# Projections of a core's own rows: three fp32r products of split operands replaced by one fp32 product of the operands as they are loaded

## The chip, the cores and the metric

One Trainium2 chip, all 8 cores. Every core runs the same program on its own rows; nothing is exchanged between them. The time is that of the slowest core in microseconds of the device; the kernel before took 348.85 us (median of 3 runs, 348.09 to 351.0).

Inside a core work TensorE (PE), VectorE (DVE), ScalarE (ACT), GpSimd (POOL) and SyncE (SP), each with a queue of its own that runs in order, and 16 DMA engines that SP and POOL hand transfers to. Engines wait for each other by semaphores.

## The reference

One layer on 2048 rows of 1024 values. All names below are of this cut.

```python
proj = jnp.einsum('bld,dc->blc', x, w_in)                       # 2048 x 2756 columns
qa, ka, va, ga, qi, ki, wi, qb, kb, vb, gb = jnp.split(proj, offsets, axis=-1)
# group A: an indexer scores all keys, each query keeps the best 256
dots = jnp.einsum('bqhd,bsd->bqhs', qi_blk, ki)
score = jnp.einsum('bqh,bqhs->bqs', w_blk * idx_scale, jax.nn.relu(dots))
_, idx = lax.top_k(jnp.where(visible, score, -jnp.inf), 256)
# attention of 8 heads over the kept keys, ALiBi over the distance, softmax, times silu(ga)
# group B: window of 128 keys, 8 heads, sinks, ALiBi, softmax, times silu(gb)
y = jnp.concatenate([ya * jax.nn.silu(ga), yb * jax.nn.silu(gb)], axis=-1)
out = layer_norm(ALPHA * x + jnp.einsum('blc,cd->bld', y, w_out))
```

The choice of the 256 keys depends on small differences between scores, so the kernel carries the low part of every operand of the projections along.

## The kernel before

Each core owns 4 chunks of 64 query rows (256 rows, two pairs of 128), so the work of all cores is alike. It computes `ki`, `ka` and `va` for all 2048 keys by itself, and everything else for its own rows.

**Split products.** Most matmuls take operands of type `float32r`, whose mantissa is cut. So an operand is split: ScalarE rounds it to a high part (`round_x`, `round_w`, ...), VectorE or GpSimd subtracts that from the whole to get a low part (`split_x`, `split_w`), and TensorE adds three products, high by high, high by low, low by high. `products` (line 910) issues them.

**Projections.** `keys(c)` and `vals(c)` work on the x chunk c (256 rows, 8 chunks), and 24 and 16 matmuls long they fill a piece of PSUM that ScalarE empties. `own(i)` is a tile of 128 columns of w for the core's own rows: tiles 2 and 3 are `qi`, 4 and 5 (`KB`, `VB`) are 512 wide since they take the chunk before too, 6 to 9 `qb`, 10 to 13 `qa`, 14 to 17 `gb`, 18 to 21 `ga`. Each is 8 contraction steps by 3 products = 24 matmuls, with `xw` (the own rows, transposed) as the moving operand. From tile 6 on, two PSUM banks alternate, so tile i waits until tile i-2 has been read out by ScalarE and VectorE. `weigh` is the same for the 4 columns `wi`.

**Where the parts of w come from.** For tiles 2 and 3 ScalarE rounds and VectorE subtracts. For the 18 tiles from 4 on, w is loaded twice: `load_w` on SP's queue brings it whole, `load_w_hi` on GpSimd's queue brings it again with the rounding in the transfer, and GpSimd's `split_w` (line 635) subtracts. There are 5 slots for w; a load waits for the tile that used the slot before. `xw` is loaded whole, rounded by ScalarE and split by GpSimd (`split_xw`).

**Top 256.** `sum` (line 1275) adds up the scores in 24 steps as the `dots` come, `sortable` turns them into 32-bit keys, and a bisection of 32 steps finds each row's 256th key: `count` (line 1308 on VectorE for pair 1, 128x2048; line 832 on ScalarE for pair 0, 128x1024), `test`, `move`. Between its steps VectorE does the low parts, the window logits (`bias_b`, lines 1383 and 1385) and the gates. Then `select` makes the mask (line 1341), `scan` and `scan_max` find each head's largest logit, and `logits`, `exp_a`, `values` run attention A. `project_*`, residual and norm end it.

**Order.** Each engine's order is a written-out table (`GPSIMD_ORDER` and its like) that `run` works off word by word; the words are the functions named here, each word taking the next index. So which piece stands ahead of which on an engine is fixed, and only semaphores decide when it starts.

Of the kernel before, what the change touches and what calls it, by code (L numbers as in the profile page):

```python
# [208 lines left out]
count relu*2 hi_ka leave_va relu*2 count hi_kb count*3 hi_va*2 count leave_vb count hi_va hi_qb count*2 hi_qb count*2
hi_qb*2 count hi_va count*2 exp_b hi_qa count exp_b hi_qa count*2 place_vb copy_b count hi_qa count hi_qa exp_b  # L210
count*2 copy_b count silu_b count exp_b count silu_b count silu_b count silu_b count copy_b count*2 silu_a copy_b
count*2 round_yb above silu_a*3 exp_a*4 leave_a exp_a*7 above exp_a leave_a round_ya exp_a*15 leave_a exp_a*13 leave_a
"""
TENSOR_ORDER = """
warm_up*6 keys vals keys*2 vals weigh vals own*2 keys vals turn_wi keys dots*2 vals dots*2 keys dots vals dots keys
dots*2 keys vals dots*2 vals dots*2 own*2 turn_va*2 own turn_va own*2 keep_warm turn_va own*2 window*2 turn_b own
turn_vb keep_warm own turn_b window own window mix_b own*2 turn_b own*2 mix_b own turn_b mix_b own mix_b scan own*2
scan*7 turn_max logits*2 values logits values logits*2 values*2 logits*2 turn_sum values logits*2 values logits*2
values*2 spread project_b values*2 scan project_b*2 values logits values scan turn_sum scan project_b spread scan
project_b*3 scan*2 project_b scan project_b*2 scan project_b scan project_b scan*2 project_b*2 scan project_a scan  # L220
project_a scan project_a scan project_b scan project_b project_a*3 turn_max project_lo logits project_a logits*3
project_a values project_lo logits*2 values logits values logits values*2 logits values logits values logits values
logits*2 values*3 logits*2 values logits values logits values logits values turn_sum logits*2 values*4 spread logits*2
values logits*2 values logits*2 values*2 logits values*2 logits values*3 turn_sum spread project_a*6 project_lo
# [3 lines left out]
split_x split_w split_wi split_w split_x*2 low_ki split_w*2 low_ka low_qi*2 split_x low_ki low_ka sum*2 split_x sum*2
sortable low_ka sum begin sum*3 low_ki test0 move0 low_ki test0 move0 sum*2 low_ka sum*2 sortable begin test0 move0
count test1 test0 move0 low_kb move1 test0 move0 count test1 low_va test0 move1 move0 count test0 test1 move0 move1  # L230
count test0 low_va test1 low_qb move1 move0 count test0 test1 move1 move0 count test0 move0 test1 low_qb move1 count
test0 test1 move0 move1 count test0 test1 move0 low_qb move1 low_qb test0 move0 count test0 test1 move1 move0 bias_b
test0 count share_b test1 move0 move1 low_va count bias_b test0 low_va move0 low_qa begin low_qa test1 move1 test0
move0 count share_b test1 test0 move1 move0 count test0 test1 move0 bias_b move1 count low_qa test1 test0 move1 move0
count test0 test1 move0 share_b bias_b test0 move1 low_qa move0 count test0 test1 move1 move0 begin test0 share_b
move0 count test0 test1 move0 move1 count test1 test0 move0 move1 count gate_b test0 test1 move0 move1 gate_b test0
# [1401 lines left out]
```

## Time and profile before

| what | value |
|---|---|
| runs | 348.85 us median (348.09, 348.85, 351.0) |
| the profiled execution | 352.43 us, span of its slowest core 350.7 us |
| cores of that execution | 340.9 to 350.7 us |
| PE busy | 284.5 us (81%) |
| DVE busy | 280.6 us (80%) |
| ACT busy | 169.9 us (48%) |
| POOL busy | 159.2 us (45%) |
| DMA | 47.87 MB, mean 137 GB/s |

The profile is of one execution and its slowest core, core 0. Busy time is the union of an engine's instructions; matmuls are pipelined, so consecutive ones overlap, and their pace is read from the starts of neighbours, not from their durations. An idle time is put down to what ended it. An fp32 matmul is recorded as two instructions.

### The profile page before, as it was taken

What the parts mean: (1) busy time and instruction counts of PE and PEld (TensorE: products, weight loads), DVE (VectorE), ACT (ScalarE), POOL (GpSimd) and SP (SyncE); (2) the same over time, 40 slices, a digit from 0 to 9 for tenths busy, and PEclk for the clock granted to TensorE, in tenths of its full rate; (3) what the DMA queues carried; (4) which work ended last, traced back from release to release, by engine and by line L of the source; (5) the groups of instructions that cost most, each with busy time, mean ns of one, the idle gap of its engine ahead of it and who ended that gap; (6) DMA issues with size and microseconds to landing.
All of it is one profiled execution on the core that took longest, in us unless ns stands there. A gap on an engine that the chain in (4) does not pass through costs nothing.

```text
span 350.7 us, 4685 instructions; the slowest of 8 cores (340.9 to 350.7 us)
## 1 busy us (share of the span) xinstructions
PE 284.5 (81%) x1692; PEld 231.4 (66%) x1692; DVE 280.6 (80%) x483; ACT 169.9 (48%) x298; POOL 159.2 (45%) x115
## 2 busy tenths in 40 slices
PE   8779999798979587796285875895697999999781
PEld 8679988787869487796284853453365777666460
DVE  0356168978999969989978989998969788988575
ACT  1347486778455646878655601554100018777200
POOL 3005498145037507357507505693468004776311
PEclk9989999999998966989679987898858999999858
DMA  7999876400767721949593099110054000000011
GB/s 191 286 317 176 309 230 228 168 3 6 233 203 277 257 104 32 268 134 311 165 286 127 3 269 341 58 50 2 0 179 120 0 3 1 0 0 2 0 62 60
DMA packets 12678, 47.87 MB, mean 137 GB/s; under 512 B 2512, under 2 KB 2512, under 8 KB 10992
## 3 DMA queue, kind: packets, MB, share of 16 engines
q1 hardware_dynamic: 7936, 29.12, 25.7%
q0 software_dynamic: 4720, 18.45, 18.4%
q8 instruction: 14, 0.23, 0.3%
q14 instruction: 8, 0.07, 0.1%
HBM read 47.56 MB, written 1.05 MB: 139 GB/s over the span
## 4 chain that ended last, share of the span: by engine, by line
PE 37%; DVE 19%; issue 14%; DMA 12%; POOL 8%; ACT 7%; SPq 1%; POOLq 0%; DVEq 0%; ACTq 0%
PE psum L910 14%; PE psum L1172 6%; DMA va_mix_whole<-w_va 5%; DVE mask L1308 4%; DVE score L1275 3%; DMA x_lo_whole<-x_parts 3%; DMA late_w_hi<-w_tiles 3%; PE psum L1108 3%; PE psum L1109 2%; PE psum L1110 2%; POOL w_lo L635 2%; POOL prob_lo L665 2%; ACT mask L832 2%; DMA w_hi<-w_tiles 2%; PE psum L1134 2%
## 5 line engine op out<-in xcount | busy, mean ns | idle before, releaser
L1308 DVE TENSOR_SCALAR_CACHE_REDUCE mask<-key,level 128x2048 bf16<-128x2048 int16 (+1 forms) x32 | 74.9, 2342 | 0.5
L910 PE MATMUL psum<-xw_hi,w_hi 128*128 128x256 f32 (+1 forms) x112 | 37.8, 338 | 15.1 <-ACT gate_b L796 6.5
L832 ACT ACTIVATE mask<-key,level 128x1024 bf16<-128x1024 int16 (+1 forms) x32 | 36.7, 1148 | 24.8 <-DVE level L1321 24.0
L910 PE MATMUL psum<-xw_hi,w_lo 128*128 128x256 f32 (+1 forms) x112 | 36.9, 330 | 0.0
L910 PE MATMUL psum<-xw_lo,w_hi 128*128 128x256 f32 (+1 forms) x112 | 36.9, 330 | 0.0
L910 PEld LDWEIGHTS psum<-xw_hi,w_hi 128*128 128x128 f32 x112 | 25.1, 224 | 16.5 <-issue 15.8
L865 ACT ACTIVATE prob_hi<-psum 128x512 fp32r<-128x512 f32 x28 | 16.7, 598 | 29.1 <-PE psum L1110 25.7
L635 POOL TENSOR_TENSOR w_lo<-w_lo_whole,w_hi 128x1024 fp32r<-128x1024 f32 x12 | 28.5, 2379 | 4.8 <-DMA w_hi<-w_tiles 4.7
L910 PE MATMUL psum<-ka_ext,qa_ext 128*128 128x512 f32 x48 | 21.2, 471 | 6.1 <-DVE row_top L1419 2.8
L1232 DVE TENSOR_TENSOR x_lo<-x_lo_whole,x_hi 128x2048 fp32r<-128x2048 f32 x5 | 14.7, 2962 | 13.8 <-ACT x_hi L712 13.8
L910 PEld LDWEIGHTS psum<-xw_lo,w_hi 128*128 128x128 f32 x112 | 25.1, 224 | 0.7
L910 PEld LDWEIGHTS psum<-xw_hi,w_lo 128*128 128x128 f32 x112 | 25.1, 224 | 0.6
L665 POOL TENSOR_TENSOR prob_lo<-prob,prob_hi 128x512 fp32r<-128x512 f32 x12 | 16.8, 1409 | 16.8 <-ACT prob_hi L873 16.8
L1109 PE MATMUL psum<-qa_mix,ka_mix 128*128 128x512 f32 x40 | 24.2, 605 | 0.0
L635 POOL TENSOR_TENSOR x_lo<-x_lo_whole,x_hi 128x2048 fp32r<-128x2048 f32 x3 | 15.4, 5145 | 15.4 <-ACT x_hi L712 15.4
L635 POOL TENSOR_TENSOR late_w_lo<-late_w_lo_whole,late_w_hi 128x1024 fp32r<-128x1024 f32 x6 | 14.2, 2368 | 16.5 <-DMA late_w_hi<-w_tiles 16.5
L1439 DVE TENSOR_TENSOR prob_lo<-psum,prob_hi 128x512 fp32r<-128x512 f32 x28 | 18.7, 685 | 3.4 <-ACT psum L866 3.3
L635 POOL TENSOR_TENSOR wo_lo_begin<-wo_lo_begin_whole,wo_hi 128x1024 fp32r<-128x1024 f32 x6 | 15.2, 2532 | 13.6 <-DMA wo_hi<-w_out 13.6
L910 PE MATMUL psum<-x_hi,kk_hi 128*128 128x256 f32 x64 | 18.5, 289 | 3.2 <-DVE kk_lo L1223 2.6
L872 ACT ACTIVATE prob<-psum 128x512 f32<-128x512 f32 x12 | 7.2, 597 | 28.0 <-PE psum L1112 24.1
L1108 PE MATMUL psum<-heads,mask 128*128 128x512 bf16 x40 | 16.2, 406 | 4.0 <-DVE qa_ext L1434 2.7
L910 PEld LDWEIGHTS psum<-ka_ext,qa_ext 128*128 128x128 f32 x48 | 10.2, 217 | 13.2 <-DVE row_top L1419 5.0
(210 smaller groups left out, 880.3 us busy)
## 6 DMA issues: line engine op xcount, KB each, us to landing
x_lo_whole<-x_parts SPq DMA_DIRECT2D x8, 1024.0 KB, 7.8
w_lo_whole<-w_tiles SPq DMA_DIRECT2D x14, 512.0 KB, 6.4
w_hi<-w_tiles POOLq DMA_DIRECT2D x12, 512.0 KB, 5.3
wo_hi<-w_out POOLq DMA_DIRECT2D x8, 512.0 KB, 4.6
late_w_lo_whole<-w_tiles SPq DMA_DIRECT2D x6, 512.0 KB, 5.4
late_w_hi<-w_tiles POOLq DMA_DIRECT2D x6, 512.0 KB, 7.2
wo_lo_begin_whole<-w_out SPq DMA_DIRECT2D x6, 512.0 KB, 11.9
xw_lo_whole<-x_windows SPq DMA_DIRECT2D x2, 1024.0 KB, 11.1
```

Of the source, the lines that this page charges most:

```text
L635: return g.tensor_tensor(lo, whole, hi.bitcast(F32), ALU.subtract)
L665: g.tensor_tensor(prob_lo[:, u % 4, :], prob[:, u % 3, :], prob_hi[:, u % 4, :].bitcast(F32), ALU.subtract).then_inc(a_low[1], 1)
L832: nc.scalar.activation(mask[:, columns(0)], keys, ACT.Sign, scale=-1.0, bias=u, accum_out=tests[:, 0, 0:1]).then_inc(counted[0], 1)
L865: nc.scalar.activation(prob_hi_u, logits, ACT.Exp, scale=HD ** -0.5)
L910: last = pe.matmul(o, a, b, start=(n == 0), stop=(n == len(triples) - 1))
L1108: pe.matmul(o, both, heads[:, s % 2, :], start=True, stop=False)
L1109: pe.matmul(o, ka_mix[:, ks], qa_mix[:, s // 2, :, rows], start=False, stop=False)
L1172: return pe.matmul(psum[:, 4 + 2 * p + m, :], y[:, k % 4, rows], w[:, cols], **flags)
L1232: v.tensor_tensor(lo, whole, hi.bitcast(F32), ALU.subtract).then_inc(x_lo_ok[0], 1)
L1275: v.scalar_tensor_tensor(o, psum[:, 4 + h, :], wi[:, p, h:h + 1], o if h else mask[:, c:c + 512], ALU.mult, ALU.add).then_inc(sum_step, 1)
L1308: v.tensor_scalar(mask[:, columns(1)], keys, u, None, ALU.is_ge, ALU.add, accum_out=tests[:, 0, 1:2]).then_inc(counted[1], 1)
L1439: v.tensor_tensor(prob_lo[:, u % 4, :], psum[:, logits_bank(s, u), :], prob_hi[:, u % 4, :].bitcast(F32), ALU.subtract).then_inc(a_low[0], 1)
```

## The change

All projections of the own rows (`own`, 20 tiles, and `weigh`) take w and `xw` as they were loaded, in fp32: 8 matmuls where there were 24. With that go the second load of 18 tiles of w (`load_w_hi`), their subtraction on GpSimd, the rounding and splitting of `xw` (twice), of w's tiles 2 and 3 and of `wi`, and the buffers for the parts. `keys` and `vals` still use split operands. `own` now waits for the landing of w itself. The loads on SP's queue stand in the same order as before. The tables of the other four engines were made anew; of them the diff shows GpSimd's.

```diff
 GPSIMD_ORDER = """
-constants load_w_hi constants split_xw split_x load_w_hi split_w split_x load_w_hi split_w*2 split_x split_xw
-constants load_w_hi*2 split_w load_w_hi split_w load_w_hi split_w load_w_hi split_w load_w_hi split_w load_w_hi
...
+constants*2 split_x*3 constants level_b constants level_b constants level_b*2 constants split_yb load_wo_hi*2
...
-                with ExitStack() as late:
-                    late_w_hi = sb(late, "late_w_hi", [P, W_SLOTS - EARLY_SLOTS, KT, P], F32R)
-                xw_hi = sb(first, "xw_hi", [P, 2, KT, OWN], F32R)
...
+                xw = sb(first, "xw", [P, 2, KT, OWN], F32)
+                w_own = sb(first, "w_own", [P, W_SLOTS, KT, P], F32)
...
-            def load_w_hi(i):
-
-                if w_before(i):
-                    pool.wait_ge(own_mm, own_count(w_before(i)))
-                pool.dma_start(w_places(i)[0], w_tiles[i - 1]).then_inc(w_hi_in[w_slot(i)], 16)
-
-            def split_w(i):
-                pool.wait_ge(*w_arrival(i))
-                pool.wait_ge(w_hi_in[w_slot(i)], 16 * w_loads(i, KB))
-                subtract(*w_places(i)).then_inc(w_lo_ok[1], 1)
...
             def own(i):
-                n = w_count(i)
-                pe.wait_ge(w_lo_ok[n[0]], n[1])
+                pe.wait_ge(*w_arrival(i))
                 if i == QI:
-                    pe.wait_ge(xw_lo_ok, 1)
+                    pe.wait_ge(xw_in[1], 16)
                 elif i == KB:
-                    pe.wait_ge(xw_lo_ok, 2)
+                    pe.wait_ge(xw_in[0], 16)
...
-                x = [t[:, 0 if wide else 1:2, :, :] for t in (xw_hi, xw_lo)]
                 products(psum[:, bank, 0:2 * OWN if wide else OWN],
-                         [(w[a][:, k, :], x[b][:, :, k, :]) for k in range(KT) for a, b in ((0, 0), (0, 1), (1, 0))]) \
-                    .then_inc(own_mm, 1)
+                         [(w[:, k, :], xw[:, 0 if wide else 1:2, k, :]) for k in range(KT)]).then_inc(own_mm, 1)
...
-                pe.wait_ge(wi_lo_ok, 1)
-                pe.wait_ge(xw_lo_ok, 1)
-                products(psum[0:IH, 6, 0:OWN],
-                         [(w[:, k, :], x[:, 1, k, :]) for k in range(KT)
-                          for x, w in ((xw_hi, wi_hi), (xw_hi, wi_lo), (xw_lo, wi_hi))]).then_inc(wi_mm, 1)
+                pe.wait_ge(wi_in, 16)
+                pe.wait_ge(xw_in[1], 16)
+                products(psum[0:IH, 6, 0:OWN], [(wi_raw[:, k, :], xw[:, 1, k, :]) for k in range(KT)]).then_inc(wi_mm, 1)
```

**TensorE before the first scores.** Before, `weigh` stood behind the second `vals`, and the two `qi` tiles behind the third (the rows of `keys` are left out; `ident` is the transposition of `wi` that `dots` waits for):

```order
L950 MATMUL psum<-x_hi,va_mix 128x256 x7
L910 MATMUL psum<-xw_hi,wi_hi 4x256 [waits xw_lo_ok,wi_lo_ok]
...
L946 MATMUL psum<-x_hi,va_mix 128x256
L948 MATMUL psum<-x_lo,va_mix 64x256 x8
L950 MATMUL psum<-x_hi,va_mix 128x256 x7
L910 MATMUL psum<-xw_hi,w_hi 128x256 [waits xw_lo_ok,early_w_lo_ok]
...
L910 MATMUL psum<-xw_hi,w_hi 128x256 [waits early_w_lo_ok]
```

Now:

```order
L870 MATMUL psum<-xw,w_own 128x256 [waits xw_in1,w_in0]
L870 MATMUL psum<-xw,w_own 128x256 x7
L870 MATMUL psum<-xw,w_own 128x256 [waits w_in1]
L870 MATMUL psum<-xw,w_own 128x256 x7
L906 MATMUL psum<-x_hi,va_mix 128x256
L908 MATMUL psum<-x_lo,va_mix 64x256 x8
L910 MATMUL psum<-x_hi,va_mix 128x256 x7
L870 MATMUL psum<-xw,wi_raw 4x256 [waits xw_in1,wi_in]
L870 MATMUL psum<-xw,wi_raw 4x256 x7
L870 MATMUL psum<-x_hi,kk_hi 128x256 [waits x_lo_ok_pool]
```

The two tiles moved ahead of the third `vals` and of `weigh`. Further on, the first `dots` moved ahead of the fifth `keys`: before, the table has `turn_wi keys dots*2`, now `turn_wi dots keys dots`.

**GpSimd, the same stretch.** Before, a load, the split of `xw` and splits of w stood around the three `split_x` (`x_lo`):

```order
L650 DMA w_hi<-w_tiles 128x1024
L623 DMA mask<-c_seen 128x3072 [waits x_hi_ok]
L635 ISA
L635 TENSOR_TENSOR xw_lo<-xw_lo_whole,xw_hi 128x2048 [waits x_hi_ok]
L635 TENSOR_TENSOR x_lo<-x_lo_whole,x_hi 128x2048 [waits x_hi_ok]
L650 DMA w_hi<-w_tiles 128x1024 [waits own_mm]
L635 TENSOR_TENSOR w_lo<-w_lo_whole,w_hi 128x1024 [waits w_hi_in2,w_in2]
L635 TENSOR_TENSOR x_lo<-x_lo_whole,x_hi 128x2048 [waits x_hi_ok]
L650 DMA w_hi<-w_tiles 128x1024 [waits own_mm]
```

Now:

```order
L603 DMA mask<-c_seen 128x3072 [waits x_hi_ok]
L615 ISA
L615 TENSOR_TENSOR x_lo<-x_lo_whole,x_hi 128x2048 [waits x_hi_ok] x3
L608 DMA bias_b<-c_bias 128x1024 [waits vals_mm,dots_mm]
L608 DMA ka_ext<-c_key_rows 64x2048
L623 TENSOR_TENSOR prob_b<-prob_b,share_b 128x4x128 [waits b_share]
```

Only the three splits of x are left there.

**TensorE around the first window logits** (`kb_hi,qb_mix`). Before, tile 10, the first of `qa`, stood ahead of them, here by its last row:

```order
L910 MATMUL psum<-xw_hi,w_lo 128x256
L910 MATMUL psum<-kb_hi,qb_mix 128x128 [waits sum_step,kb_lo_ok,qb_lo_ok]
L910 MATMUL psum<-kb_lo,qb_mix 128x128
L910 MATMUL psum<-kb_hi,qb_mix 128x128
L910 MATMUL psum<-kb_lo,qb_mix 128x128
```

Now tile 10 stands behind the first window:

```order
L870 MATMUL psum<-xw,w_own 128x256 [waits qb_lo_ok,w_in4]
L870 MATMUL psum<-xw,w_own 128x256 x7
L870 MATMUL psum<-kb_hi,qb_mix 128x128 [waits sum_step,kb_lo_ok,qb_lo_ok]
...
L870 MATMUL psum<-kb_lo,qb_mix 128x128
L870 MATMUL psum<-xw,w_own 128x256 [waits qb_lo_ok,w_in0]
L870 MATMUL psum<-xw,w_own 128x256 x7
```

The tile ahead of the window is tile 9, which the window needs itself.

## Rows read from the trace of the kernel before

**Rows 1.** Stages of core 0: length; busy PE, PEld, DVE, ACT, POOL; clock, DMA, GB/s.
```profile
15.00:55.00 40.00, 34.81 (x267) 33.22 (x268) 20.27 (x19) 22.36 (x27) 19.44 (x7) 0.96 0.91 269
55.00:93.00 38.00, 34.23 (x211) 29.72 (x210) 34.33 (x42) 27.65 (x35) 15.72 (x8) 1.00 0.33 103
93.00:202.00 109.00, 80.78 (x572) 75.13 (x570) 100.55 (x235) 68.43 (x148) 52.24 (x39) 0.86 0.57 182
254.00:351.00 97.00, 83.59 (x328) 57.87 (x326) 75.30 (x122) 31.85 (x60) 42.59 (x31) 0.87 0.12 39
```

**Rows 2.** Spans of cores: the slowest and the fastest.
```profile
core 0: 350.7 us, clock 0.893
core 6: 340.9 us, clock 0.913
```

**Rows 3.** The chain of waits up to the first score sum: start, us, what.
```profile
3.44 15.84 DMA va_mix_whole<-w_va
26.23 12.04 DMA x_lo_whole<-x_parts
40.28 4.62 POOL x_lo L635
55.25 0.76 DVE score L1275
```

**Rows 4.** Timeline of PE, split tiles: two at 256 columns, two at 512.
```profile
142.94 0.28 PE L910 MATMUL psum<-xw_hi,w_hi 128*128 128x256 f32 x1
143.06 0.28 PE L910 MATMUL psum<-xw_lo,w_hi 128*128 128x256 f32 x1
...
85.49 0.39 PE L910 MATMUL psum<-xw_hi,w_hi 128*128 128x512 f32 x1
85.72 0.39 PE L910 MATMUL psum<-xw_lo,w_hi 128*128 128x512 f32 x1
```

**Rows 5.** Timeline of PE: tile 10, its first and eighth step.
```profile
122.78 0.55 PE L910 MATMUL psum<-xw_hi,w_hi 128*128 128x256 f32 x1 [3.57 <-DVE qb_mix L1364]
...
127.39 0.41 PE L910 MATMUL psum<-xw_hi,w_hi 128*128 128x256 f32 x1
```

**Rows 6.** Timeline of PE: fp32 matmuls (L1167, L1055) and their successors.
```profile
314.72 1.07 PE L1167 MATMUL psum<-shares,ones 128*64 128x512 f32 x2
315.72 0.39 PE L1108 MATMUL psum<-heads,mask 128*128 128x512 bf16 x1
...
154.33 0.65 PE L1055 MATMUL psum<-turned_b,vb 128*64 128x256 f32 x4
154.91 0.39 PE L910 MATMUL psum<-xw_hi,late_w_hi 128*128 128x256 f32 x1
```

**Rows 7.** Transfers: timeline of POOL, stage 0 to 20, issues on the page.
```profile
3.69 0.58 POOL L650 DMA_DIRECT2D w_hi<-w_tiles  x1
...
0.00:20.00 20.00, 16.27 (x214) 16.16 (x215) 3.43 (x2) 4.84 (x5) 3.41 (x14) 1.00 0.90 250
...
w_hi<-w_tiles POOLq DMA_DIRECT2D x12, 512.0 KB, 5.3
```

**Rows 8.** Timelines of DVE and POOL: the same subtraction alone and beside GpSimd's.
```profile
22.59 4.49 DVE L1232 TENSOR_TENSOR x_lo<-x_lo_whole,x_hi 128x2048 fp32r<-128x2048 f32 x2
58.35 4.47 DVE L1232 TENSOR_TENSOR x_lo<-x_lo_whole,x_hi 128x2048 fp32r<-128x2048 f32 x1
...
58.27 2.40 POOL L635 TENSOR_TENSOR w_lo<-w_lo_whole,w_hi 128x1024 fp32r<-128x1024 f32 x1 [0.82 <-DMA w_hi<-w_tiles]
```

**Rows 9.** Waits of DVE (93 to 215) and of PE (93 to 203): total, times, longest.
```profile
DVE minus_b L1383 <- PE psum L910: 2.5, 1, 2.5
...
PE psum L910 <- POOL late_w_lo L635: 2.6, 1, 2.6
```

**Rows 10.** Timeline of DVE: the first count of pair 1, the mask of pair 0.
```profile
93.49 2.34 DVE L1308 TENSOR_SCALAR_CACHE_REDUCE mask<-key,level 128x2048 bf16<-128x2048 int16 x1
...
201.01 0.75 DVE L1341 TENSOR_SCALAR mask<-dist,level 128x1024 bf16<-128x1024 f32 x1
```

More of the change, by code:

```diff
@@ L209 @@
[L209 to L212, printed above, removed]
+round_x round_w*2 round_x*2 hi_ki hi_ka hi_qi round_x hi_qi round_x wi_rows leave_va hi_ka leave_wi hi_ki round_x
@@ new lines @@
+relu*2 round_x relu*3 round_x relu hi_ki hi_ka relu count leave_va relu leave_va hi_ki count relu*2 hi_ka relu*2
+leave_va count hi_kb count*3 hi_va*2 leave_vb count*2 hi_qb count hi_qb count hi_qb count hi_va count hi_qb count*3
+exp_b hi_va hi_qa count hi_qa copy_b count*2 place_vb exp_b hi_qa count*2 hi_qa count exp_b count copy_b count silu_b
+count silu_b exp_b count silu_b count*2 silu_b count*2 copy_b count copy_b silu_a count*2 round_yb above silu_a*3
+exp_a*6 leave_a exp_a*5 above exp_a leave_a round_ya exp_a*15 leave_a exp_a*13 leave_a
@@ L213 @@
 """
 TENSOR_ORDER = """
[L215 to L224, printed above, removed]
@@ L225 @@
-project_a*2 project_lo
+warm_up*6 keys vals keys vals keys own*2 vals weigh keys vals turn_wi dots keys dots vals dots*2 keys dots vals dots
+keys dots*2 keys dots vals dots vals dots*2 own turn_va*2 own*3 turn_va own*2 window own turn_va keep_warm own turn_b
+turn_vb window*2 own*2 window turn_b own mix_b keep_warm own turn_b own*2 mix_b own turn_b mix_b own mix_b own scan*2
+own scan*6 turn_max logits*3 values*2 logits values logits*2 values*3 logits*2 turn_sum values logits*3 project_b
+values spread values scan project_b values project_b values logits scan values turn_sum scan project_b spread
@@ L226 @@
+turn_sum spread project_a*5 project_lo project_a*3 project_lo
 """
 VECTOR_ORDER = """
[L228 to L236, printed above, removed]
@@ L242 @@
-join_a low_a add_a low_a add_a low_a share_a low_a add_a low_a add_a gate_a low_a*2 add_a low_a add_a low_a*3 add_a
-low_a add_a low_a add_a join_a share_a gate_a split_ya norm residual*2 norm
+split_x split_w*2 split_x*2 low_qi low_ki split_x low_qi low_ka low_ki sum*2 split_x sum low_ka sum sortable sum*2
+low_ka begin sum test0 move0 low_ki sum test0 low_ki sum move0 sum*3 sortable begin count test1 low_ka test0 move0
+move1 low_kb test0 move0 test0 move0 count test0 test1 move0 move1 low_va count test0 move0 test1 low_va move1 count
@@ L403, in core_kernel @@
         const_in = [sem(f"const_in{i}") for i in range(4)]
-        w_hi_in = [sem(f"w_hi_in{i}") for i in range(W_SLOTS)]
         wo_hi_in = [sem(f"wo_hi_in{k}") for k in range(KT)]
@@ L512, in w_places @@
             slot = w_slot(i)
-            if slot < EARLY_SLOTS:
-                return tuple(t[:, slot, :, :] for t in (w_hi, w_lo, w_lo_whole))
-            return tuple(t[:, slot - EARLY_SLOTS, :, :] for t in (late_w_hi, late_w_lo, late_w_lo_whole))
+            return w_own[:, slot, :, :]
         def w_arrival(i):
@@ L893, in _ @@
             run(SCALAR_ORDER, {
-                "round_w": (round_w, each(KB)), "round_wi": (round_wi, ONCE), "round_x": (round_x, each(N_X)),
+                "round_w": (round_w, each(QI)),
+                "round_x": (round_x, [(m,) for m in range(N_X) if X_ITEMS[m][0] == "x"]),
                 "hi_ki": (hi_ki, each(GROUPS)), "hi_ka": (hi_ka, each(GROUPS)), "leave_va": (leave_va, each(GROUPS)),
```

76 lines of the change are left out of this document (31 added, 45 removed).

## The prediction

> **What bounds the kernel now.** I read the stages first [rows 1]: busy time of each engine over its length, and what the clock and the transfers did there. There are three regimes on core 0. Until 55 us no engine is full; transfers run at 269 GB/s and 91% of the DMA engines' time, and the chain of waits [rows 3] goes through a landing (`va`, 15.84 us after its issue at 3.44), another (x chunk 3, 12.04 us from 26.23), GpSimd's subtraction for it (4.62 us) and reaches the first score sum on VectorE at 55.25. From 55 to 93 VectorE (34.3 of 38 us) and TensorE (34.2) are both nearly full. From 93 to 202, the bisection, VectorE is the bound: 100.6 of 109 us, while TensorE stands idle for 28 us, at a mean granted clock of 0.86, and GpSimd is busy for 52 us, mostly with splits of w. What comes after the mask of pair 0, written at 201 [rows 10], is not touched by the change but for its start.
>
> So the 18 loads and subtractions that disappear are worth nothing as busy time of GpSimd. They count where they delay a landing, slow VectorE or hold up a tile that VectorE then waits for.
>
> **What it costs: TensorE.** A split tile of 256 columns runs 24 matmuls at a pace of 0.12 us (142.94 to 143.06) [rows 4]: 2.88 us at the full clock of 2.4 GHz. At the half clock of 1.2 GHz seven steps took 127.39 - 122.78 = 4.61 us [rows 5], so a tile 5.3 us. No row shows an fp32 tile of this shape. The nearest are [rows 6]: an fp32 matmul of 512 columns, two records, with 1.00 us to its successor's start, so 0.50 us for 256 columns and 4.0 us for eight; and four records of 256 columns in 0.58 us (154.33 to 154.91), which are two matmuls on different halves of the output that can run beside each other, so 0.29 us each at least, 2.3 us for eight. The first is one isolated matmul whose fill and weight load are in the 1.00, so eight in a row should be somewhat below it. A split matmul's pace for 512 columns is 0.23 us (85.49 to 85.72) [rows 4]; four such streams would be 0.92 us, and 0.46 for half the columns, 3.6 us per tile. I take 3.6, with 2.3 and 4.0 as ends. Per tile that is 0.7 us more.
>
> Of the Trainium skill, "FP8 and Floating Point Precision", section "TensorE Precision Notes", speaks against the change: it gives true FP32 four passes through the array, high and low parts in all pairings, where the kernel's splitting does with three. By four passes against three a tile would be 2.88 x 4/3 = 3.84 us, an estimate from that page and the pace, and the 20 tiles would add some 4 us more to TensorE than I count.
>
> The sum for TensorE: 18 narrow tiles x 0.7 = 12.6 us; the two wide ones 16 x 0.46 = 7.4 in place of 24 x 0.23 = 5.5, 1.9 each; `weigh` 3.6 in place of 2.9, 0.7. Of the 17 us, 2 x 0.7 + 0.7 = 2.1 lie before the first scores, and 11.2 + 3.8 = 15 lie behind them in the bisection. There 28 us stand idle [rows 1], so 13 are left, more if the clock is kept up better: the 81 us of busy time there were done at 0.86. I cost the 15 us at nothing. The cover is the idle time of TensorE; where it is gone, every further microsecond delays a `scan`, `window` or low part that VectorE waits for.
>
> **What it gives before 93 us.** The first `load_w_hi` was issued at 3.69 and brought 512 KB in a stage that moved 250 GB/s [rows 7]: 2.1 us of transfer time ahead of or beside the landing of `va`. I take 1.5 for the first `vals`, between 0 (had it been served behind) and 2.1. TensorE's work from there to the first `dots` was 4 `keys`, 3 `vals`, `weigh` and 2 tiles, 96 + 48 + 24 + 48 = 216 matmuls x 0.12 = 25.9 us; now, with `dots` ahead of the fifth `keys`, it is 120 matmuls (14.4 us), 7.2 for the tiles and 3.6 for `weigh`, 25.2 us. So the first score comes 1.5 + 0.7 = 2.2 us earlier, at about 53. Counted with the postponed `keys` (2.9 us), TensorE is no further on than before (1.5 gained by the landing, 2.1 spent).
>
> VectorE gains more. Its subtraction for an x chunk takes 2.25 us (two in 4.49), but 4.47 us at 58.35, beside GpSimd's split of w from 58.27 to 60.67 [rows 8]. That split is gone: 2.2 us. The two splits of w on VectorE lay in its idle time and give nothing; nor do the roundings of ScalarE, which had landings to wait for. VectorE could thus begin the bisection 2.2 + 2.2 = 4.4 us earlier, while TensorE on its own order would be some 0 earlier and has 3.8 us of idle time between 55 and 93 to give up. Between 0.3 and 4.4 I take 2.8.
>
> **What it gives in the bisection.** VectorE's own work is the same. Of its waits the longest single one is 2.5 us, for the first window logits [rows 9]. They stood behind tile 10, which had itself waited 3.57 us for VectorE and then ran at the half clock [rows 5]. In the new order tile 10 is behind the window, so this wait goes. TensorE's wait of 2.6 us for `late_w_lo` goes too, but it delays a `ga` tile that nobody needs yet: nothing. What is late next is a `test` that waits for ScalarE's count, which none of this touches. I take 2.5, between -2 (the longer tiles give it back) and 5.
>
> **The sum.** 2.8 + 2.5 = 5.3 us of 352.4 for the profiled execution. That one lies 3.6 us above the median of the runs; the same 5.3 us from 348.85 gives 343.5.
>
> **Rivals.**
>
> *A, gains before 93 and gives back in the bisection.* With 15 us more work TensorE hands tiles on later, two banks alternate, and VectorE's fixed order has no other work to put in front of a late low part. For it: TensorE has 28 us of idle time but in pieces that are tied to the evacuation of a bank. Against: the order is made anew, and the pieces are where a longer tile would fall. With 2.8 us won before 93 and 2 to 4 lost after, the time is 348 to 350, no difference.
>
> *B, slower: TensorE becomes the bound of the bisection.* Its place is the stretch from tile 6 to the first `scan`. If the fp32 tile costs 4.0 us at the full clock and twice that at the half, and half of the tiles fall on the half clock, the 16 narrow tiles take 8 x 4.0 + 8 x 8.0 = 96 us against 8 x 2.9 + 8 x 5.3 = 66 before: 30 more, above the 28 that are idle, and only some 20 of those can be used where the work is due. That is 10 us late, less 4 from before 93 and the window: about 355. It decides from some 20 us of added work on; at 15 it does not happen. Against it: longer runs of TensorE have kept the clock at 1.00 from 55 to 93 [rows 1], so fewer tiles should fall on the half clock, not more.
>
> *C, faster than forecast.* Cores differ by 10 us [rows 2] though their work is alike, so the slowest has stalls that the fastest has not. If loads that land alone and tiles that wait for no GpSimd take the slowest core half-way to the fastest, 5 us come on top: 338.
>
> *D, a tile of 3.9 us*, just under the upper row [rows 6]. TensorE then has 15 + 16 x 0.3 = 20 us more to do in the bisection, at the point where B begins to decide, and loses some 3 us there: 346.5 to 347. Four passes, as the page above has them, would come out here.
>
> That the work isn't removed is no case: in GpSimd's order the loads and splits are gone.
>
> **Numbers.** A measurement of this kernel tells about 1% (3.5 us) from no change: faster is below 345.4, slower above 352.3. My case has 0.48 and covers 341 to 346.5, of which 0.42 lies below 345.4 and 0.06 in the 1%. A has 0.19, all within 1% but for 0.01 slower. D has 0.06, within 1%. B has 0.13, of which 0.11 is slower. C has 0.14, all faster. That makes faster 0.56, within 1% 0.32, slower 0.12. The range must keep 8 in 10: from 338, the middle of C, which leaves 0.07 below, to 351, which leaves 0.13 with B above.
>
> **What would show it.** An fp32 tile's sixteen records at a pace of 0.22 us, 3.6 us per tile at the full clock. The first score sum (line 1275 before) near 53, its x subtractions all at 2.3 us, and VectorE's first count near 90.5 rather than 93.5 [rows 10]. No wait of 2.5 us for the first window. TensorE's busy time in the bisection up by about 15 us, its clock above 0.86 there. The mask of pair 0 near 196, and the stretch from there to the end as long as before, 149 us. The prediction is wrong if VectorE's waits for TensorE in the bisection exceed 5 us in sum (A or B), if the tile is above 4 us at the full clock, or if the stretch after the mask changes by more than 2 us, for which I have no term.

## The result, and the profile after

The changed kernel takes 351.8 us in the median of 20 runs, the kernel before 350.3 us in 20 runs beside them; the ratio of the two is 1.0045 (95% interval 1.0027 to 1.0062). Forecast were 343.5 us and a range up to 351. So the outcome is no difference beyond 1%, to the slower side, and just outside the range. (Executions in which one die ran over 1% longer than the other at a lower granted clock, or that took over 1.5% more than the fastest of their kernel, are left out of all ratios: 3 of 100 of the kernel before, but 4 of 20 of the changed kernel, 8 of 12 of e1_guard, 9 of 12 of e3_old_order and 11 of 15 of e6_old_guards, so that over all their executions the last three take 351.4, 353.3 and 350.4 us in the median, for a reason that no run here shows.)

The stages of core 0 of the profiled execution (350.86 us), with the columns of [rows 1]:

```profile
15.00:55.00 40.00, 36.23 (x251) 32.04 (x250) 15.55 (x17) 20.06 (x24) 9.04 (x3) 1.00 0.77 237
55.00:93.00 38.00, 33.29 (x176) 26.22 (x175) 33.24 (x39) 22.45 (x29) 6.34 (x4) 0.91 0.26 84
93.00:202.00 109.00, 90.15 (x445) 72.26 (x443) 99.16 (x235) 69.66 (x151) 9.62 (x10) 0.92 0.34 111
254.00:351.00 97.00, 79.61 (x312) 54.54 (x316) 77.12 (x122) 31.68 (x59) 41.49 (x31) 0.87 0.12 39
```

The change did what it says: GpSimd's busy time falls from 52.2 to 9.6 us in the bisection and its transfers from 182 to 111 GB/s; TensorE's busy time grows by 9.4 us there, at a clock of 0.92 in place of 0.86. VectorE stays the bound (99.2 of 109 us).

The first score sum and the count and mask that answer to [rows 10], from VectorE's timeline on core 0:

```profile
51.92 0.75 DVE L1226 SCALAR_TENSOR_TENSOR score<-psum,wi,mask 128x512 f32<-128x512 f32 x1 [1.47 <-ACT psum L725]
...
94.03 2.35 DVE L1259 TENSOR_SCALAR_CACHE_REDUCE mask<-key,level 128x2048 bf16<-128x2048 int16 x1
...
200.63 0.75 DVE L1292 TENSOR_SCALAR mask<-dist,level 128x1024 bf16<-128x1024 f32 x1
```

The first score is 3.3 us earlier than in [rows 3], the first count 0.5 us later than in [rows 10]. So 3.9 us are lost between the two. The spans of the cores, which in one execution do work that is alike, say that this isn't so everywhere:

```profile
core 0: 349.1 us, clock 0.916
core 1: 340.8 us, clock 0.928
...
core 3: 340.5 us, clock 0.928
...
core 5: 338.4 us, clock 0.928
...
core 7: 347.1 us, clock 0.922
```

Cores 1, 3 and 5 start the first count at 88.0 to 88.8 us, the other five at 92.8 to 94.5, and nothing lies between. What differs is one operation, the last step of `sortable(0)`, which copies the upper halves of pair 0's sortable scores into 16-bit keys. VectorE's and GpSimd's timelines of core 0, then of core 1:

```profile
62.77 1.23 DVE L1237 TENSOR_TENSOR score<-score,dist 128x1024 int32<-128x1024 int32 x1
64.03 5.06 DVE L1238 COPY key<-score 128x1024 int16<-128x1024 int16 x1
69.13 0.75 DVE L1226 SCALAR_TENSOR_TENSOR score<-psum,wi,mask 128x512 f32<-128x512 f32 x1
...
63.98 4.56 POOL L615 TENSOR_TENSOR x_lo<-x_lo_whole,x_hi 128x2048 fp32r<-128x2048 f32 x1 [8.29 <-ACT x_hi L675]
```
```profile
64.28 0.69 DVE L1238 COPY key<-score 128x1024 int16<-128x1024 int16 x1
65.01 0.75 DVE L1226 SCALAR_TENSOR_TENSOR score<-psum,wi,mask 128x512 f32<-128x512 f32 x1
...
64.84 4.61 POOL L615 TENSOR_TENSOR x_lo<-x_lo_whole,x_hi 128x2048 fp32r<-128x2048 f32 x1 [8.89 <-ACT x_hi L675]
```

On core 0 GpSimd's subtraction for x chunk 7 began 0.05 us ahead of the copy, and the copy of 0.69 us ended only after it, 4.37 us late; so on all five late cores, with 0.05 to 0.07 us between the two starts. On core 1 GpSimd came when the copy was nearly done, and the score sums that ran beside it kept their 0.75 us. On core 3 it came only 0.03 us behind the copy's start, and there GpSimd is the one that is held, 5.14 us against 4.56:

```profile
63.48 0.69 DVE L1238 COPY key<-score 128x1024 int16<-128x1024 int16 x1
...
63.51 5.14 POOL L615 TENSOR_TENSOR x_lo<-x_lo_whole,x_hi 128x2048 fp32r<-128x2048 f32 x1 [8.35 <-ACT x_hi L675]
```

So it is the order of the two starts that decides, and less than 0.1 us lies between both outcomes. The Trainium skill, "SBUF — State Buffer", section "SBUF: two separate sides", has this as a lock on a pair of ports that VectorE and GpSimd share: of a GpSimd instruction and a VectorE one that needs the shared pair too, whichever starts first has it for its whole length and the other is blocked. The rows of cores 0 and 3 agree.

In the kernel before, GpSimd's subtraction on core 0 began 0.02 us after the copy had ended, 0.71 us behind its start, and the copy was free:

```profile
67.93 0.69 DVE L1287 COPY key<-score 128x1024 int16<-128x1024 int16 x1
...
68.64 4.60 POOL L635 TENSOR_TENSOR x_lo<-x_lo_whole,x_hi 128x2048 fp32r<-128x2048 f32 x1 [7.97 <-ACT x_hi L712]
```

On its cores 2, 3, 4, 6 and 7 the start lay 2.4 us behind. GpSimd starts 0.07 to 0.08 us after ScalarE's rounding of the chunk (`x_hi`) has ended, so what moved is that rounding against the copy.

What follows on TensorE of core 0 (timeline): it stands idle for 4.12 us, waiting for the score sums, and restarts at a pace of 0.43 us for 512 columns at a granted clock of 0.50, against 0.23 at the full one [rows 4]:

```profile
66.41 0.28 PE L870 MATMUL psum<-x_hi,kk_lo 128*128 128x256 f32 x1
70.81 0.77 PE L870 MATMUL psum<-ki_hi,qi_mix 128*128 128x512 f32 x1 [4.12 <-DVE score L1226]
71.38 0.63 PE L870 MATMUL psum<-ki_lo,qi_mix 128*128 128x512 f32 x1
71.81 0.63 PE L870 MATMUL psum<-ki_hi,qi_mix 128*128 128x512 f32 x1
```

The fp32 tiles, from TensorE's timeline: two narrow tiles from 30.10 to 36.82, `weigh`, a wide tile from 86.24 to 93.11, all at a granted clock of 1.00, and one narrow tile at a mean granted clock of 0.61:

```profile
30.10 7.07 PE L870 MATMUL psum<-xw,w_own 128*128 128x256 f32 x32
36.82 0.47 PE L906 MATMUL psum<-x_hi,va_mix 128*128 128x256 f32 x1
...
86.24 7.03 PE L870 MATMUL psum<-xw,w_own 128*128 128x512 f32 x16
93.11 1.11 PE L971 MATMUL psum<-halves,va_both 128*128 128x64 f32 x9
...
128.88 5.98 PE L870 MATMUL psum<-xw,w_own 128*128 128x256 f32 x16
```

At the full clock that is 3.36 us for a narrow tile, 0.21 us for each of its sixteen records. And VectorE's waits from 93 to 202, where [rows 9] had the window's 2.5 us:

```profile
DVE tests L1266 <- ACT mask L791: 3.5, 3, 1.9
DVE yt L1353 <- PE psum L1010: 1.9, 2, 1.0
DVE values_mix L1202 <- ACT values_mix L675: 1.7, 1, 1.7
```

VectorE itself works less in the bisection than before. From the first count to the mask of pair 0 it is busy for 98.1 us before and 97.0 after in the mean of the cores (99.2 and 97.0 on core 0). GpSimd's splits of w no longer hold it up, as they did this operation on core 0, before (with the split beside it) and after:

```profile
164.00 2.90 DVE L1295 TENSOR_SCALAR dist<-key,level 128x2048 f32<-128x2048 int16 x1
163.43 2.39 POOL L635 TENSOR_TENSOR w_lo<-w_lo_whole,w_hi 128x1024 fp32r<-128x1024 f32 x1 [0.81 <-DMA w_hi<-w_tiles]
...
164.97 1.28 DVE L1246 TENSOR_SCALAR dist<-key,level 128x2048 f32<-128x2048 int16 x1
```

Its idle time there grew, from 7.0 to 9.3 us. The means over the eight cores separate the stretches (us; spans and starts as in the rows above):

| | first score | first count | count to mask of pair 0 | mask to the end |
|---|---|---|---|---|
| before | 54.4 | 91.6 | 105.0 | 148.7 |
| after | 51.7 | 91.7 | 106.4 | 146.0 |

Three things have to be explained: the copy (+4.4 on five cores), the bisection (+1.3) and what lies behind it, the tail (-2.7); and of each, whether the computation brings it or the new order.

### The profile page after: what moved, and what is told of

It is laid out like the page before. It is cut to its first block, busy times and chain, and to the rows that moved or that the text cites. A ratio compares the mean times of both kernels' runs of the same rounds, so it can differ in the third digit from the quotient of the medians.

```text
span 349.1 us, 4279 instructions; the slowest of 8 cores (338.4 to 349.1 us)
## 1 busy us (share of the span) xinstructions
PE 291.3 (83%) x1518; PEld 220.1 (63%) x1524; DVE 277.7 (80%) x480; ACT 164.3 (47%) x293; POOL 96.6 (28%) x77
## 4 chain that ended last, share of the span: by engine, by line
DVE 44%; PE 36%; issue 7%; ACT 5%; DMA 4%; POOL 1%; SPq 1%; POOLq 0%; DVEq 0%; ACTq 0%
PE psum L870 20%; DVE mask L1259 15%; PE psum L1127 5%; DMA va_mix_whole<-w_va 4%; DVE score L1226 3%; DVE level L1272 2%; DVE score L1290 2%; DVE key L1238 2%; PE psum L1122 2%; PE psum L1064 1%; DVE tests L1266 1%; ACT mask L791 1%; DVE x_lo L1183 1%; DVE dist L1291 1%; PE psum L1065 1%
## 5 line engine op out<-in xcount | busy, mean ns | idle before, releaser
L870 PE MATMUL psum<-xw,w_own 128*128 128x256 f32 (+1 forms) x320 | 85.6, 427 | 6.4 <-DVE qb_mix L1315 3.1
L870 PEld LDWEIGHTS psum<-xw,w_own 128*128 128x128 f32 x320 | 64.3, 204 | 24.8 <-issue 15.9
L623 POOL TENSOR_TENSOR prob_b<-prob_b,share_b 128x512 f32<-128x512 f32 x4 | 4.1, 1035 | 88.8 <-DVE share_b L1346 88.8
L1183 DVE TENSOR_TENSOR x_lo<-x_lo_whole,x_hi 128x2048 fp32r<-128x2048 f32 x5 | 12.1, 2437 | 13.5 <-ACT x_hi L675 13.5
L870 PE MATMUL psum<-x_lo,kk_hi 128*128 128x256 f32 x64 | 18.3, 287 | 0.0
L870 PE MATMUL psum<-x_hi,kk_lo 128*128 128x256 f32 x64 | 18.2, 285 | 0.0
L675 ACT ACTIVATE x_hi<-x_lo_whole 128x2048 fp32r<-128x2048 f32 x8 | 15.3, 1910 | 5.2 <-DMA x_lo_whole<-x_parts 5.1
L725 ACT ACTIVATE psum<-psum 128x1024 f32<-128x1024 f32 x12 | 12.1, 1008 | 11.9 <-PE psum L870 11.8
L876 PE MATMUL psum<-ones 128*64 128x64 f32 x256 | 16.7, 231 | 1.1 <-POOL minus_half L595 1.1
L876 PEld LDWEIGHTS psum<-ones 128*64 128x64 f32 x256 | 16.5, 147 | 1.3 <-POOL minus_half L595 1.1
```

The source lines that it names most:

```text
L675: return nc.scalar.activation(dst, src, ACT.Copy, **kw)
L870: last = pe.matmul(o, a, b, start=(n == 0), stop=(n == len(triples) - 1))
L876: pe.matmul(psum[0:HD, 7, 0:HD], ones[:, :], ones[:, :], start=True, stop=True)
L1183: v.tensor_tensor(lo, whole, hi.bitcast(F32), ALU.subtract).then_inc(x_lo_ok[0], 1)
```

## The experiments

My theory was that the copy is the loss that counts, since the slowest core is practically always one that meets GpSimd; that the bisection's growth is the order's; and that the shorter tail is a meeting of the same kind that has gone. The rivals stand in each expectation.

**e1_guard.** GpSimd's subtraction for chunk 7 is held until the copy has run (`prep` counts the steps of `sortable`, and the copy is the third).

```
 def split_x(m):
     pool.wait_ge(x_hi_ok, X_ITEMS[m][1] + 1)
+    if X_ITEMS[m] == ("x", 7):
+        pool.wait_ge(prep, 3)
```

> The changed kernel; GpSimd's third x_lo subtraction (x chunk 7) now waits until VectorE's copy of pair 0's keys has run. Theory (the copy is held 4.4 us by that subtraction on cores 0, 2, 4, 6, 7, and the slowest core is one of these): the copy takes 0.7 us on all eight cores, the first count starts at 88 to 90 us on all of them (now 88 on three, 93 to 94.5 on five), the slowest core ends 4 us earlier, the time is 346.5 to 348 us (351.8 now), ratio to the kernel before 0.990. Rival 1 (the late first count is TensorE's: half clock after a gap, late chunk 7): the copy gets short but the first count stays at 93 to 94.5 on the five cores, time 351 to 352. Rival 2 (the gain is given back in the bisection's other chains): first count 89, mask within 1 us of now, time 350 to 351.

Ratio to the kernel before 0.993 (0.990 to 0.997). Core 0, VectorE and GpSimd:

```profile
65.45 0.69 DVE L1240 COPY key<-score 128x1024 int16<-128x1024 int16 x1
...
66.30 4.62 POOL L615 TENSOR_TENSOR x_lo<-x_lo_whole,x_hi 128x2048 fp32r<-128x2048 f32 x1 [9.18 <-DVE key L1240]
```

The copy takes 0.69 us on all eight cores, and the first count lies at 89.2 us in the mean, 87.6 to 91.8; cores 0, 3 and 4 are late because their first score already is (53.4 to 54.9). Rivals 1 and 2 fall. The gain of one wait is 1.1% (0.993 against 1.0045), 3.9 us on 350, close to the 4.4 us of the copy. The profiled execution's slowest core is now core 7 with 346.6 us, for a reason that belongs to the tail (below).

**e2_serial.** The opposite: the copy waits for that subtraction on every core (`dve.wait_ge(x_lo_ok[1], 3)` ahead of it).

> The changed kernel; VectorE's copy of pair 0's keys now waits until GpSimd's third x_lo subtraction is done, on every core. Theory (being held by it and waiting for it cost the same): first count at 93 to 94.5 us on all eight cores, cores 1, 3 and 5 grow from spans of 338 to 341 us to 343 to 345, the slowest core and so the time stay within 1 us of 351.8. Rival (another cause makes the five cores late, and the copy is not on the path): cores 1, 3 and 5 keep a first count of 88 to 89 and spans of 338 to 341.

Ratio 1.003 (1.001 to 1.005). The first count lies at 92.8 to 95.0 us on all eight cores, the spans of cores 1, 3 and 5 are 345.2, 345.5 and 345.2 us (340.8, 340.5 and 338.4 in the changed kernel). Core 1 on VectorE:

```profile
67.83 0.69 DVE L1240 COPY key<-score 128x1024 int16<-128x1024 int16 x1 [4.64 <-POOL x_lo L615]
```

So being held and waiting cost the same, and both are on the path: the spans of the three cores grew by 4.4 to 6.8 us.

**e3_old_order and e8_old_again.** The changed computation with the order tables of the kernel before, the removed words struck out, as on GpSimd:

```
-constants load_w_hi constants split_xw split_x load_w_hi split_w split_x load_w_hi split_w*2 split_x split_xw
-constants load_w_hi*2 split_w ...
+constants*2 split_x*3 constants ...
```

> The changed kernel's computation (fp32 tiles of the own rows, no second load, no rounding, no splitting of them) with the instruction order of the kernel before on all engines, the removed items struck out. Theory (the earlier first score is mostly the freed transfers and ScalarE, 0.7 us of it the order; the collision of the key copy hangs on some tenths of a us, not on the computation): first score at 52 to 53 us (51.65 mean now, 54.3 before). If the copy escapes, first count near 89.5, time 347 to 349; if it collides, first count near 94, time 351 to 353. Rival (fp32 tiles themselves cost the time in the bisection): first count to mask 108 us or more against 105 before, time over 351 though the copy escapes.

> e3_old_order once more, for a profile in which no core is held back by its clock. Theory: first score 52 to 53 us, the key copy 0.7 us on all cores, first count to mask 104 to 105.5 us on average (105.0 in the kernel before, 106.4 in the changed one), VectorE's waits for ScalarE's counts 1.5 us against 3.5 to 4.7 in the new order, the window wait of 2 us there again; gate_out's yt products 3 to 4.5 us longer by the meeting with GpSimd as in the kernel before. Rival (fp32 tiles cost the bisection in any order): 106 us or more.

Ratio of e3_old_order 0.991 (0.988 to 0.994), from 3 of its 12 executions; e8_old_again has none. What follows counts the cores whose granted clock was like the changed kernel's: 2 and 3 of e3_old_order, 6 and 7 of e8_old_again (0.92 each), and 0 and 1 of e6_old_guards below (0.93 and 0.94), which has this order too. First score 51.6 to 54.0 us, the copy 0.69 us everywhere (on core 2 of e3_old_order it ended at 63.23, and GpSimd's subtraction began at 64.92), first count 88.5 to 90.8. Count to mask takes 103.8, 105.4, 103.6, 104.2, 103.4 and 101.9 us, 103.7 in the mean: shorter than before (105.0), where the new order has 106.4. VectorE's waits in it, core 2 of e3_old_order:

```profile
DVE minus_b L1334 <- PE psum L870: 2.0, 1, 2.0
DVE tests L1266 <- ACT mask L791: 1.5, 4, 0.7
DVE yt L1353 <- issue: 0.9, 1, 0.9
```

The window's wait is there as before the change. It is the order that took it away, and the order has put 2.0 to 3.1 us more of waiting for ScalarE's counts in its place (3.5 to 4.6 us on the cores of the changed kernel, 1.5 on each of these six, 2.1 in the mean of the kernel before), and further waits for `values_mix` and `yt`. The rival, fp32 tiles that cost the bisection whatever the order, falls as far as the sum goes.

These runs also answer the question of the copy and of the tail. On all 32 cores of the four profiles in the old order (with e6_old_guards and e10_old_half below) GpSimd's subtraction began 2.4 to 2.9 us behind the copy's start: the meeting at the copy comes from the new order, not from the computation. And from the mask to the end the four cores of e3_old_order and e8_old_again take 149.1, 149.8, 148.7 and 149.7 us, as in the kernel before (148.7) and not as in the changed one (146.0): the shorter tail is the new order's too.

**e7_half_tiles and e10_old_half.** Tiles 6 to 21 with four of their eight steps, in the new and in the old order.

```
-[(w[:, k, :], xw[:, 0 if wide else 1:2, k, :]) for k in range(KT)]
+[(w[:, k, :], xw[:, 0 if wide else 1:2, k, :]) for k in range(KT if i < KB + 2 else KT // 2)]
```

> The changed kernel with tiles 6 to 21 of the own rows summed over half of the model dimension (4 of 8 steps; the other half is left out), so TensorE has 16 x 1.75 = 28 us less to do in the bisection. Theory (TensorE's fp32 time is covered there, and the 1.4 us that the bisection grew are waits for ScalarE's counts that the new order sets): first count to mask of pair 0 stays at 105.5 to 106.5 us, VectorE's waits for ScalarE's counts at 3.5 to 4.7 us. Rival (longer fp32 tiles delay ScalarE's copies and so its counts): the stretch falls to 104 us or less and these waits to 2 us or less.

> e3_old_order with tiles 6 to 21 summed over half of the model dimension, as in e7_half_tiles (the other half is left out). Theory (in the old order TensorE's tiles lie in its waits, in the new one 2.9 of 28 us of them come onto the path): first count to mask of pair 0 within 0.7 us of the 104.0 that whole tiles take in this order, and the half tiles of both orders end up alike (103.5 in e7_half_tiles). Rival (tile time is exposed in either order): 101.5 us or less.

In the new order the stretch falls to 102.9 to 104.1 us, 103.4 in the mean, 2.9 less; the waits for ScalarE's counts to 2.6 to 3.6 us. My theory missed: TensorE's time there isn't fully covered. The rival's 104 us or less came, its waits of 2 us or less didn't. In the old order the stretch is 102.1 us (cores 2 to 7, at a granted clock of 0.87 to 0.89; the two others had 0.82 and 0.83), 1.6 less than with whole tiles. Theory had 103.3 or more, the rival 101.5 or less, and it lies between; that both orders would end up alike is wrong too. So some 27 us less of TensorE's work (16 x 1.68, at the full clock) give 2.9 or 1.6 us, 6 to 11% of it, though VectorE is the bound and TensorE idle for 109 - 90 = 19 us with whole tiles.

By which way the time comes back differs, in the mean of the cores. In the new order VectorE waits 1.1 us less for ScalarE's counts (4.2 to 3.1), 0.8 less ahead of `yt` (1.8 to 1.0), and the 0.9 for `values_mix` go. In the old order the waits for the counts stay at 1.5 us, and what goes is 0.7 us for `qa_mix`, a copy of ScalarE, and a gap of 1.1 us ahead of `yt`. That a tile which ends later is copied later by ScalarE, and its count comes after the copy, fits the first and is not shown by itself.

**e4_before_tail.** The kernel before; from the fifth on, GpSimd's subtractions of `w_out` wait for `gate_out(1)`.

```
 def split_wo(k):
+    if k >= 4:
+        pool.wait_ge(a_gated, 2)
```

> The kernel before; GpSimd's subtractions of w_out's rows from the fifth on wait until gate_out(1) has run on VectorE. Theory (2 to 3 us of the change's shorter tail is that gate_out's yt products no longer meet those subtractions): yt products of slot 1 take 1.6 to 2 us together less on every core, mask of pair 0 to the end 146 to 147 us (148.7 mean before), time 347.5 to 348.8 (350.3 before), ratio 0.993 to 0.997. Rival (the shorter tail is the new order of the tail itself): the stretch stays at 148 to 149, ratio 0.999 to 1.001.

Ratio 0.996 (0.994 to 0.998). The products `yt` of slot 1 on core 0, in the kernel before with GpSimd's two subtractions beside them, then in e4_before_tail:

```profile
262.38 3.95 DVE L1483 TENSOR_TENSOR yt<-out_a,share_gate 64x256 f32<-64x256 f32 x2
...
260.74 2.36 POOL L635 TENSOR_TENSOR wo_lo_begin<-wo_lo_begin_whole,wo_hi 128x1024 fp32r<-128x1024 f32 x1 [3.32 <-DMA wo_hi<-w_out]
263.65 2.39 POOL L635 TENSOR_TENSOR wo_lo_begin<-wo_lo_begin_whole,wo_hi 128x1024 fp32r<-128x1024 f32 x1
```
```profile
257.77 0.85 DVE L1485 TENSOR_TENSOR yt<-out_a,share_gate 64x256 f32<-64x256 f32 x2
```

That is 3.1 us less here, and all eight cores now have 0.85 us, where the kernel before had 2.95 to 5.43: more than I expected. Mask to the end is 146.4 us in the mean (148.7 before, 146.0 in the changed kernel). So 2.3 of the 2.7 us by which the change shortened its tail can be had in the kernel before with one wait, and the meeting is enough to explain them. In the changed kernel the two products take 0.85 to 1.56 us on seven cores and 2.99 on core 0. In the old order the meeting is back with the fp32 tiles, 4.1 to 5.3 us on three of the four cores named above. So the new order escapes it, and not always: in e1_guard, which has the new order, four cores meet it with 2.0 to 4.1 us.

**e5_guards and e6_old_guards.** The copy's wait of e1_guard, and two more in the tail, in the new and in the old order, as a version that might beat both kernels: GpSimd's fourth subtraction of `w_out` waits until both masks are written, the sixth until `split_ya(0)` has run. Two of GpSimd's loads stand ahead of the fourth now, and on TensorE the second `spread` ahead of one `project_b`. The waits:

```
 def split_wo(k):
+    if k == 3:
+        pool.wait_ge(mask_ok, PAIRS)
+    if k == 5:
+        pool.wait_ge(ya_lo_ok, 1)
```

> e1_guard, and GpSimd's subtractions of w_out's rows kept off VectorE's operations behind the bisection too: the fourth waits until pair 1's mask is written, the sixth until split_ya(0) has run; two of its loads go ahead of the fourth, and TensorE's second spread goes ahead of one project_b. Theory (these meetings cost 2.0 us in select(1) on nearly every core and 0 to 5 us in gate_out and split_ya, all on VectorE's chain): mask of pair 0 to the end falls by 2 to 4 us, ratio to the kernel before 0.983 to 0.989 (e1_guard 0.993), time 344.5 to 346.5 us. Rival (TensorE or GpSimd, not VectorE, sets that stretch's end, so the time comes back): the operations get short, ratio stays 0.990 to 0.994.

> e3_old_order with the same three guards as e5_guards. Theory (the old order's bisection is 1.5 to 2 us shorter on this computation than the new one's, the meetings cost the same in both): ratio to the kernel before 0.980 to 0.986, 1 to 2 us faster than e5_guards. Rival (the new order's tail or first score makes up for it): e5_guards and this within 0.3% of each other.

Ratios 0.987 (0.982 to 0.992) and 0.984 (0.980 to 0.988). Core 7 shows best what the tail's part is: in e1_guard its operations behind the bisection met GpSimd in four places, of which these are three,

```profile
246.73 3.24 DVE L1294 TENSOR_SCALAR mask<-dist,level 128x2048 bf16<-128x2048 f32 x1
256.54 4.07 DVE L1436 TENSOR_TENSOR yt<-out_a,share_gate 64x256 f32<-64x256 f32 x2
261.80 2.85 DVE L1445 TENSOR_TENSOR ya_lo<-yt,ya_hi 128x512 fp32r<-128x512 f32 x1
```

and in e5_guards these are free (the fourth, `dist` in `select(1)`, takes 3.2 us in both, beside another of GpSimd's operations):

```profile
246.59 1.29 DVE L1298 TENSOR_SCALAR mask<-dist,level 128x2048 bf16<-128x2048 f32 x1
253.77 0.85 DVE L1440 TENSOR_TENSOR yt<-out_a,share_gate 64x256 f32<-64x256 f32 x2
259.24 0.69 DVE L1449 TENSOR_TENSOR ya_lo<-yt,ya_hi 128x512 fp32r<-128x512 f32 x1
```

Its span goes from 346.6 to 339.8 us, and the cores lie within 338.0 and 341.2 us, where they spread over 8.3 us in e1_guard and 10.7 in the changed kernel. Mask to the end is 145.1 us in the mean, 1.1 less than in e1_guard, where 2 to 4 were expected: most cores of that execution had met GpSimd in fewer places than core 7. That e6_old_guards beats e5_guards isn't shown: the intervals overlap, and each rests on 4 executions. Both beat both kernels, by 1.3 to 2.0%.

**e9_spliced.** e5_guards with the new order up to pair 1's first count and the old one behind it.

> e5_guards with its instruction orders cut in two: up to pair 1's first count (on TensorE the last dots, on ScalarE the last relu) the new order, behind it the order of the kernel before. Theory (the new order is worth 0.7 us before the scores and costs 2 us in the bisection, by where it puts TensorE's own tiles and ScalarE's copies against its counts): first count 88 to 89 us, from there to the mask of pair 0 104 us (106.1 in e5_guards), VectorE's waits for ScalarE's counts 1.5 us instead of 3.5 to 4.7, time 342.5 to 344.5 us, ratio to the kernel before 0.977 to 0.983. Rival (the 2 us come with fp32 tiles starting earlier and not with the order behind the scores): the stretch stays at 106, ratio 0.985 to 0.990.

A clear miss: ratio 0.995 (0.992 to 0.998). The first count is at 87.6 to 89.0 us as expected, but count to mask takes 107.8 to 110.1 us, longer than in either whole order. Core 2, VectorE's waits there:

```profile
DVE values_mix L1208 <- ACT values_mix L681: 3.0, 1, 3.0
DVE tests L1272 <- ACT mask L797: 2.5, 4, 1.2
DVE minus_b L1340 <- PE psum L876: 2.0, 1, 2.0
```

The window's wait of the old order is there and one for `values_mix` comes on top. So "the order behind the scores" couldn't be had by itself here. It speaks for neither theory, and how much of the 2.7 us between the orders (106.4 and 103.7) comes from which word of the tables stays open.

## Why the prediction missed

**The base** is a small part. The forecast was 5.3 us off 348.85, the median of 3 runs, where 20 runs give 350.3; from there it would have been 345. What missed is the difference: 5.3 us faster were forecast, and it came out 0.45% slower, 1.6 us.

**TensorE's tile** was sized nearly right: 3.36 us measured, 3.6 forecast, a wide one 6.87 against 7.4. Rival D's tile of 3.9 us falls. The Trainium skill ("FP8 and Floating Point Precision", "TensorE Precision Notes") gives true FP32 four passes, and by the pace of a split product that was an estimate of 3.84 us. The trace shows less: 3.36 to 2.88 is 1.17 and not 4/3, and the measurement decides on the time. How many passes the array makes isn't seen in it, so it may be that one of them costs less than a split product. TensorE's busy time grew by 9.4 us in the bisection and not by 15, for the shorter tile and because the clock was 0.92 there.

**The first score** was forecast 2.2 us earlier, at 53; it is 2.7 us earlier in the mean and at 51.92 on core 0. `va` landed at 17.54 against 19.28 [rows 3], 1.7 us where I took 1.5, of which 0.4 is an earlier issue (3.04 against 3.44). In the old order the six cores counted above have it at 51.6 to 54.0, so most of it is the computation's.

**VectorE before 93 us is the step that failed.** I took 2.8 us at the first count. The terms were not bad, as e1_guard and e5_guards show: with the copy free the first count is 2.4 and 3.2 us earlier in the mean, and VectorE's own subtractions take 2.30 and 2.29 us at two places of core 0 (one meets GpSimd for 3.02 at 40). Left out was what the earlier VectorE would run into. I had read that a subtraction of 2.25 us takes 4.47 beside GpSimd's [rows 8], and booked the meetings that the change takes away; I didn't ask which of the remaining GpSimd operations VectorE would now meet, and where the new order puts them. In the trace that I had, chunk 7's subtraction began 0.71 us behind the copy's start on core 0. It now begins 0.05 us ahead of it, which costs 4.4 us on five cores of eight, and the time is that of the slowest. On core 0 the first count came 0.5 us later instead of 2.8 earlier.

**The bisection.** The window's wait of 2.5 us is gone as forecast, TensorE's clock is above 0.86 as forecast, but the gain of 2.5 us isn't there: +1.3 us in the mean, -0.9 on core 0. "VectorE's own work is the same" was wrong to the good side, by 1.1 us in the mean, since its meetings with the splits of w went; the waits grew by more. "What is late next is a `test` that waits for ScalarE's count, which none of this touches" was the wrong sentence. The new order touches it (1.5 us of such waits in the old order, 3.5 to 4.6 in the new), and so do the tiles (1.1 us less with half tiles, e7_half_tiles). Its own test, waits of VectorE for TensorE above 5 us, didn't trip; the waits were for ScalarE. I costed the 15 us of TensorE at nothing. By the 6 to 11% of e7_half_tiles and e10_old_half, the 9.4 us that came would cost 0.6 to 1.0 us, an estimate, since those runs took work away and none added it.

**Behind the mask** I had no term and named a change of more than 2 us as a sign that the prediction is wrong. It was 2.7 us shorter, by the new order: e4_before_tail gets 2.3 of it without the change, and in the old order the changed computation has none of it on the four cores read (148.7 to 149.8 us).

**Of the rivals** A, 348 to 350, came nearest to the 351.8, but by another mechanism: its gain before 93 us was never there on the five cores. B's bound, TensorE, didn't come. C's idea that stalls set the spread between cores is what e5_guards shows, 3.2 us of spread in place of 10.7, but the change itself didn't remove them.

**In sum**, the computation in the old order is worth 0.9% (0.991), and the change as made gives it back by the meeting at the copy, which its new order brought; e1_guard, 0.993, has most of it again with one wait. Between the two orders the bisection (2.7 us longer in the new) and the tail (some 3 us shorter) nearly cancel.

## What to carry to other kernels

When a change moves VectorE in time, list GpSimd's long operations near its path and ask which VectorE operation each will meet now, by the distance between the two starts in the trace: it was 0.71 us before on core 0 and -0.07 to 0.56 us after on the eight cores, and the price was 4.4 us. Where a pair stands that close, order it by a wait; that was worth as much (1.1%, and 1.8% with the tail's) as the change of computation in the old order (0.9%). A new order table is a change of its own: run it apart from the new computation. And a mean that doesn't move at a milestone is to be read core by core: 88 and 93 us, with nothing between, is a coin toss and no average.

## What the runs showed of the hardware

- Which VectorE operations GpSimd's subtraction holds up: the 16-bit copy with stride 2 (0.69 to 5.06 us), the products `yt` of two SBUF operands (0.85 to 3.95 for two), the subtraction `ya_lo` (0.69 to 2.85), the bf16 mask from f32 with one input (1.29 to 3.24). Score sums that read PSUM kept 0.75 us beside the same instruction.
- The copy that came 0.05 us behind GpSimd's start waited for nearly all of its 4.56 us. A copy that had begun first took its 0.69 us, and GpSimd's record is longer instead: it began 0.03, 0.11 and 0.56 us behind the copy's start on cores 3, 5 and 1, took 5.14, 5.06 and 4.61 us, and ended 4.48 us after the copy each time.
- An fp32 matmul of 256 columns is two records with 0.42 us in all to its successor, 0.86 us for 512 columns, at the full clock of 2.4 GHz; three float32r products took 0.36 us. At a mean granted clock of 0.61 a tile of eight was busy for 5.98 us, against 3.36.
- Taking some 27 us of TensorE's work out of a stretch that VectorE bounds shortened it by 2.9 us in one instruction order and by 1.6 us in another.
